# A layer with routed experts: the first column half of the output normalized ahead of the second, and normalized rows stored in the gather's order

### What does this kernel compute?

```python
x = x + gate_m * mixer(h, ...)
h = rms_norm(x, norm_ffn_g) * (1.0 + scale_f) + shift_f
# each token: the best of 4 groups, then its best 2 of 8 experts, with weights `combine`
for gi in range(N_GROUPS):
    a = jnp.einsum('nd,edf->nef', t, w_gate[gi])      # (1024 x 512) per expert
    u = jnp.einsum('nd,edf->nef', t, w_up[gi])
    hid = jax.nn.silu(a) * u * combine[:, gi, :, None]
    out = out + jnp.einsum('nef,efd->nd', hid, w_down[gi])
x = x + gate_f * out
return rms_norm(x, norm_final_g)
```

### What was edited?

The rows of the second norm are stored so that block `j` holds every eighth channel, side by side; VectorE reads `x_sb` with that stride when it normalizes them, and the gather takes contiguous columns. In the last quad the two scatters of the first column half come right behind that half's products, ahead of the products of the second half. VectorE multiplies that half by `final_g` before it scales the second half's `y`. The squares of the last norm go to other buffers, since `xn` holds these products by then. The final scaling of the first half is by one factor per row, by VectorE for row tile 0 and by ScalarE for row tile 1; the second half is done as whole rows were before.

```diff
+        xgT_flat = xgT.rearrange("p j s -> p (j s)")
+        square_out = [xgT_flat[:, 0:U], xgT_flat[:, U:2 * U], hid, ea]
...
             for t in range(TT):
-                sp.wait_ge(out_ready, t + 1)
+                sp.wait_ge(out_ready, 2 * t + 2)
                 sp.dma_start(out_rows[t], xn[:, t, :]).then_inc(out_written, 16)
...
-                        last = mm(ps_xy[:, j * P:(j + 1) * P], xn[:, t, j::KD], pick[:, t, :],
+                        last = mm(ps_xy[:, j * P:(j + 1) * P], xn[:, t, j * P:(j + 1) * P], pick[:, t, :],
                                   start=(t == 0), stop=(t == TT - 1))
...
                 for j in (2, 3):
                     last = expert_out(j, n, lambda k: last_w[n][:, k, j - 2, :])
                 last.then_inc(down_used, 1)
-            pe.wait_ge(placeT_ready, q + 2)
-            for n in range(2):
+                pe.wait_ge(placeT_ready, q + 2)
                 pe.wait_ge(y_ready, q + (n + 1))
                 for t in range(TT):
                     scatter(t, n, True).then_inc(acc_done, 1)
...
-                nc.scalar.activation(xn[:, t, cols], src, ACT.Square, scale=D ** -0.5,
+                dst = xn[:, t, cols] if which < 2 else square_out[2 * part + t]
+                nc.scalar.activation(dst, src, ACT.Square, scale=D ** -0.5,
                                      accum_out=mean_sq[:, which, t, part:part + 1]).then_inc(squares, 1)
...
                     half_norm(2, t, n)
+            act.wait_ge(gained, TT)
+            act.wait_ge(last_step, TT)
+            nc.scalar.activation(xn[:, TT - 1, 0:U], xn[:, TT - 1, 0:U], ACT.Copy,
+                                 scale=inv_rms[:, 2, TT - 1:TT]).then_inc(out_ready, 1)
...
-                ts(xn[:, t, :], x_sb[:, t, :], inv_rms[:, which, t:t + 1], None, ALU.mult).then_inc(xn_ready, 1)
+                if which == 0:
+                    ts(xn[:, t, :], x_sb[:, t, :], inv_rms[:, 0, t:t + 1], None, ALU.mult).then_inc(xn_ready, 1)
+                else:
+                    ts(xn[:, t, :].rearrange("p (j q) -> p j q", j=KD),
+                       x_sb[:, t, :].rearrange("p (q j) -> p j q", j=KD),
+                       inv_rms[:, 1, t:t + 1], None, ALU.mult).then_inc(xn_ready, 1)
...
             for n in range(2):
                 cols = slice(n * U, (n + 1) * U)
+                if n == 1:
+                    for t in range(TT):
+                        dve.wait_ge(squares, 4 * TT + 2 * t + 1)
+                        tt(xn[:, t, 0:U], acc[:, t, 0:U], final_g[:, 0:U], ALU.mult).then_inc(gained, 1)
                 dve.wait_ge(down_used, q * KF + (3 + n))
                 tt(y_sb[:, cols], ps_xy[:, cols], gate_ffn[:, cols], ALU.mult).then_inc(y_ready, 1)
...
-                stt(xn[:, t, :], acc[:, t, :], inv_rms[:, 2, t:t + 1], final_g[:, :],
+                stt(xn[:, t, U:D], acc[:, t, U:D], inv_rms[:, 2, t:t + 1], final_g[:, U:D],
                     ALU.mult, ALU.mult).then_inc(out_ready, 1)
+                if t < TT - 1:
+                    dve.wait_ge(gained, t + 1)
+                    ts(xn[:, t, 0:U], xn[:, t, 0:U], inv_rms[:, 2, t:t + 1], None,
+                       ALU.mult).then_inc(out_ready, 1)
```

More of the change, by code:

```diff
@@ L330, in hybrid_retention_moe_layer @@
         out_ready = sem("out_ready")
+        gained = sem("gained")
         block = ctx.enter_context(nc.Block())
```

### What does the profiler show before the change?

One profiled execution on the slowest core, in us unless ns is written; L12 is line 12 of the kernel. 1 busy time (PEld: TensorE's weight loads), 2 busy tenths in 40 slices (PEclk: granted clock), 3 DMA queues, 4 the chain that ended last, 5 costly groups with the idle time before them and its releaser, 6 DMA issues.

```text
span 675.3 us, 6553 instructions
## 1 busy us (share of the span) xinstructions
PE 521.1 (77%) x2683; PEld 263.9 (39%) x2683; DVE 198.2 (29%) x332; ACT 62.3 (9%) x130; POOL 12.9 (2%) x56
## 2 busy tenths in 40 slices
PE   2899999999997995794676769567775965776484
PEld 0454788558454461261152116114311611431121
DVE  1055647784856322011101202111120202112012
ACT  3131010120131110010000001000000100001002
POOL 3020000000001000000000000000000000000000
PEclk9779999996998999698779669877966987896887
DMA  9999894885479499999999999999999999999991
GB/s 306 389 304 386 317 346 160 312 309 234 182 308 381 167 425 421 409 423 424 421 421 422 423 417 423 423 423 421 423 422 418 424 422 423 421 422 423 422 397 76
DMA packets 53840, 247.93 MB, mean 367 GB/s; under 512 B 5667, under 2 KB 5691, under 8 KB 29758
## 3 DMA queue, kind: packets, MB, share of 16 engines
q1 hardware_dynamic: 53822, 247.68, 91.7%
HBM read 246.63 MB, written 1.05 MB: 367 GB/s over the span
## 4 chain that ended last, share of the span: by engine, by line
PE 55%; DMA 38%; DVE 2%; SPq 2%; issue 1%; ACT 1%; DVEq 0%; ACTq 0%
DMA ring<-in_expert_w_up 34%; PE ps L754 11%; PE ps L741 9%; PE ps L555 9%; PE ps L568 6%; PE ps L655 4%; PE ps L781 4%; PE ps L747 3%; DMA ring<-in_ada_w 3%; PE ps L545 2%; DMA arena<-in_expert_w_down 2%; PE ps L530 1%; SPq L440 1%; DVE arena L1383 1%; PE ps L706 1%
## 5 line engine op out<-in xcount | busy, mean ns | idle before, releaser
L754 PE MATMUL ps<-ring,arena 128*32 128x512 f32 x768 | 154.9, 783 | 84.2 <-issue 55.1
L754 PEld LDWEIGHTS ps<-ring,arena 128*32 128x32 f32 x768 | 42.2, 138 | 192.8 <-issue 192.7
L781 PE MATMUL ps<-late_gate,arena 128*32 128x512 f32 x480 | 70.0, 736 | 39.1 <-DMA late_gate<-in_expert_w_down 31.0
L754 PE MATMUL ps<-arena 128*32 128x512 f32 x256 | 70.5, 706 | 0.0
L741 PEld LDWEIGHTS ps<-arena,xn 128*128 128x128 f32 x256 | 61.6, 335 | 6.6 <-issue 6.1
L741 PE MATMUL ps<-arena,xn 128*128 128x128 f32 x256 | 63.1, 409 | 0.4 <-DVE arena L1323 0.4
L555 PE MATMUL ps<-ring,late_gate 128*128 128x512 f32 x128 | 58.3, 612 | 1.7 <-ACT late_gate L921 1.7
L781 PEld LDWEIGHTS ps<-late_gate,arena 128*32 128x32 f32 x480 | 19.5, 131 | 84.0 <-issue 82.4
L568 PE MATMUL ps<-late_gate,ring 128*128 128x256 f32 x192 | 41.9, 379 | 0.0
L1379 DVE TENSOR_TENSOR arena<-ps,gate_ffn 128x1024 f32<-128x1024 f32 x7 | 8.6, 1225 | 102.7 <-PE ps L781 102.7
L1366 DVE TENSOR_SCALAR arena<-arena 128x512 f32<-128x512 f32 x8 | 3.4, 427 | 119.7 <-ACT arena L1002 119.7
(11 more groups left out here) (222 smaller groups left out, 338.0 us busy)
## 6 DMA issues: line engine op xcount, KB each, us to landing
ring<-in_expert_w_up SPq DMA_DIRECT2D x32, 2048.0 KB, 32.4
late_gate<-in_expert_w_down SPq DMA_DIRECT2D x30, 2048.0 KB, 14.5
ring<-in_expert_w_gate SPq DMA_DIRECT2D x16, 2048.0 KB, 17.5
arena<-in_expert_w_gate SPq DMA_DIRECT2D x16, 2048.0 KB, 21.9
ring<-in_ada_w SPq DMA_DIRECT2D x12, 2048.0 KB, 12.2
ring<-in_w_in SPq DMA_DIRECT2D x7, 2048.0 KB, 11.6
ring<-in_w_out SPq DMA_DIRECT2D x2, 2048.0 KB, 9.7
ring<-in_expert_w_down SPq DMA_DIRECT2D x4, 512.0 KB, 16.2
```

The source lines that it names most:

```text
L754: last = mm(dst[SLOTS * k:SLOTS * (k + 1), :], xgT[:, j, SLOTS * k:SLOTS * (k + 1)], w[2 * h + k // 2][:, k % 2, jj, :], start=(j == 0), s ...
L781: last = mm(ps_xy[SLOTS * k:SLOTS * (k + 1), n * 512:(n + 1) * 512], hidT[:, j, SLOTS * k:SLOTS * (k + 1)], w(k), start=(j == 0), stop=(j ...
```

### How long did it take before?

| what | before |
|---|---|
| median of 3 runs | 673.89 us (671.95 to 676.18) |
| the profiled execution | 677.04 us, span 675.3 us |
| TensorE busy | 521.1 us (77%) |
| VectorE, ScalarE busy | 198.2 us (29%), 62.3 us (9%) |
| read from memory | 246.63 MB, 367 GB/s over the span |
| transfers' share, 320 to 600 us | 1.01 of the 16 engines, 421 to 422 GB/s |
| mean granted TensorE clock | 0.867 of full speed |

### Did it help?

New time over old: 0.9939, so faster.

| | before | with the change |
|---|---|---|
| median of 11 runs each | 676.18 us (671.95 to 679.68) | 671.02 us (669.62 to 674.04) |
| ratio to before | | 0.9939, 95% interval 0.9917 to 0.9961 |
| the profiled execution, and its span | 677.04 us, 675.3 us | 671.8 us, 670.0 us |

The ratio is 4.1 us of 676.18 us (2.6 to 5.6 us by the interval): faster, by about half of the 7.6 us that the prediction counted. (The median of before stood at 673.89 us of 3 runs when the prediction was made.) One execution of the changed kernel in the later runs, 801.1 us at a mean granted clock of 0.56, and one of before, 682.81 us, are left out of the ratios.

What follows compares the result with a forecast made beforehand. Expert-weight transfers were taken to bound the kernel from about 230 to 660 us, so gains come only ahead and behind: 673.9 - 3.2 - 4.4 = 666.3 us, range 663.5 to 670.0.

Steps and rivals of the forecast that it cites:

- the 7.6 us that the prediction counted: Whole kernel: 3.2 us saved ahead of the expert-weight transfers and 4.4 us behind them, taken from 673.9 us.
- 3.2 us gained ahead of the stream of expert weights: Ahead of the expert-weight transfers: first gather 3.7 us shorter, strided first row 0.5 us longer, net about 3.2 us.
- 4.4 us behind it: Behind the expert-weight transfers: last row ready at about 667.8 us instead of 672.2, or 2.5 us saved at low pace.
- The stream bounds the middle: From about 230 to 660 us: expert-weight transfers at about 422 GB/s set the time; TensorE savings there are worth nothing.
- First gather from 7.9 to 4.2 us: First gather, ahead of the stream: contiguous tiles run at 8 instructions in 1.04 us, saving 3.7 us on the path.
- The strided row costs 0.5 us: First normalized row, ahead of the gather: strided VectorE read grows from 0.75 to 1.22 us, delaying the residual step.
- The end gains 4.4 us: After the last weights: faster matmuls, earlier scatters and halved VectorE work ready the last row 4.4 us sooner.
- 1.7 us for a faster clock in the last 16 matmuls: At the end: first half's scatter fills TensorE's 3.41 us idle gap; 16 matmuls take 1.93 us, not 3.64.
- 2.7 us for the reordering behind them: Behind the last matmuls: second-half scatters follow at once, row 0's square waits less, its VectorE work halves; 2.7 us saved.

### Why was the prediction half right: the clock?

The prediction was 666.3 us (663.5 to 670.0), from 3.2 us gained ahead of the stream of expert weights and 4.4 us behind it. Measured was 671.02 us, a ratio of 0.9939: 4.1 us less by the ratio, and 1.0 us over the range. The kernel before measured 676.18 us in the same runs, 2.3 us above the median that the prediction subtracted from (673.89 us); at the ratio that median would become 669.8 us, inside the range. So on which side of the bound the time fell was in part chance. That only about half of the 7.6 us came was not: the interval is 2.6 to 5.6 us.

**The main cause.** Both gains are there in the traces, and each was priced at a level of TensorE's clock that its stretch did not have, or had only in some runs. The first gather was priced at the full clock, 4.2 us, and ran mostly at half: 5.36 to 6.75 us in three traces. The old end, from the last weights' matmuls to the end of the span, was priced from a trace at half clock, 14.58 us, and ran at full clock in two of three traces: 11.85 and 11.86 us.

**The stream bounds the middle: right.** The prediction said that between the two ends the transfers of the expert weights set the time, and TensorE time saved there is worth nothing. From the first reload of a weight buffer behind the first gather to the last weights' matmuls it took 432.0 to 433.6 us in all eight traces (before, the change twice, each half of the change alone, and three with added matmuls), though with contiguous rows seven gathers there became 4 us shorter each. The four traces with contiguous rows have 432.0 to 432.4 us, the four with strided ones 432.5 to 433.6: about 0.8 us, which the prediction had not counted. A part of it fits a thin place near 280 us that all four strided traces show and only one of the four contiguous ones: the loads issued so far run out as the next ones are issued, and the transfers fall from about 422 GB/s to between 205 and 307 for a slice of 0.4 us or more. By those slices it costs an estimated 0.1 to 0.6 us in a trace. That link was read from the traces and not tried alone.

**First gather from 7.9 to 4.2 us: this step failed.** The step took the pace of 8 instructions in 1.04 us from an earlier stage. The gather took 6.75 us, and so 1.2 us were gained up to the first reload where 3.7 were counted. The pace came from 128-column matmuls that ran at a clock of 1.00, while the clock stood at 0.50 through 6 us of the first gather, after TensorE had worked 1.98 of 5 us beside the routing on VectorE. With three extra matmuls of 512 columns in that idle time the clock held, the gather took 3.84 us, and the first reload was issued 7.69 us after the gather's start instead of 10.60 (before: 11.77). That stands in the trace; the timed runs with the extra matmuls, 671.47 us, do not show it beside the 671.02 us of the change.

The same matmuls in the kernel before changed nothing (7.91 us, 11.77 us), because the strided load gives 0.25 us per instruction at 0.50 as at 1.00. The loads themselves show it. With the stride their median is 337 ns in the old first gather, mostly at 0.50, and 336 ns in a later gather at 1.00; side by side it is 333 ns in the new first gather, mostly at 0.50, and 192 ns in a later one at 1.00. So the old gather showed no sign of its clock, and the new one became sensitive to it: contiguous, it takes 0.12 us per instruction at 1.00 (3.84 us over 32) and over 0.21 at 0.50 (6.75 us over 32, of which the last few ran at the higher clock).

The Trainium skill, TensorE: Matmul & The Clock Gate, Part 1, says that the throttled state is the default and that activity releases it. The contiguous first gather agrees, with 0.50 behind the idle time and 1.00 once the extra matmuls filled it. Not every row does: behind the same matmuls the clock fell to 0.50 within the strided gather, in which matmuls followed one another without idle time.

The Trainium skill, SBUF — State Buffer, section on Door 1 (the DMA port swizzle), says that each access that crosses to a new 16-byte line pays a penalty. The loads at the full clock agree: 336 ns with a step of 32 bytes, 192 ns side by side. At 0.50 the two differ by only 4 ns (337 and 333).

**The strided row costs 0.5 us: right.** VectorE took 1.19 us in place of 0.75 for the first row, which it now reads with a stride, and the residual step behind it waited. From that row's start to the first gather it is 19.1 to 19.2 us in the four traces with this row and 18.7 to 18.8 in the other four, 0.4 us more.

**The end gains 4.4 us: the mechanism was right, its price not.** The step counted 1.7 us for a faster clock in the last 16 matmuls, once the first half's scatter fills TensorE's wait for the last weights, and 2.7 us for the reordering behind them. Against the trace that the prediction was made from, the last row is ready 4.3 us sooner and the span ends 3.8 us sooner (10.77 for 14.58 us; the output transfers, issued closer together, took 0.45 us more). But that trace's execution took 677.04 us, 3.2 us more than the 673.89 us from which its gain was taken off, and the low clock of its old end was one of two outcomes: with the old end unchanged, other traces took 11.85 and 11.86 us, at full clock behind the same 3.4 us of idle time. With matmuls added to that idle time the old end took 11.79 us in its trace, yet the timed runs gained only 0.7 us (interval -1.4 to 2.8 us), so the slow end was probably there in only some of the runs of before; the interval does not settle in how many. At equal clock the reordering is worth 11.8 - 10.7 = 1.1 us, and the clock the other 2.7 us (14.58 to 11.85): the two terms came out nearly the other way round, as the clock also slowed the four scatters (eight instructions, 4.79 us against 3.70). The new end also fills the gap with useful scatters, and showed the full clock in all four of its traces (10.7 to 10.8 us).

**The sum, put right.** Ahead: 1.2, 1.4 and 2.6 us sooner in the three traces with contiguous rows and no added work, less 0.4 us for the strided row: 0.8 to 2.2 us where 3.2 were counted. In the stream: about 0.8 us. Behind: 1.1 us, or 3.8 in a run whose old end was slow, where 4.4 were counted. That is 2.7 to 6.8 us, against 4.1 and 4.9 us in two sets of runs. The stored order alone measured 1.8 us (-0.4 to 4.1) and the new end alone 2.1 us (-0.2 to 4.4), which fits but is too coarse to split further. How often the old end was slow, and what sets how long the gather stays at 0.50, stays open.

### What carries over to other kernels?

Before pricing a shortened TensorE stage, read the granted clock of that very stretch, and what the engine did just ahead of it: a row from elsewhere at 1.00 does not price a stage that begins at 0.50. Here the strided loads set the pace and hid the clock; once they were mended, the clock became the next limit. Work in the idle time ahead then took the gather from 6.75 to 3.84 us in a trace, a gain that the timed runs have yet to show. A stretch behind an idle time can have either clock from run to run, so one trace does not tell what it costs; take a second trace of the same instructions before counting the difference as a gain.

### What was not expected of the hardware?

- The strided gather ran at 0.25 us per instruction at granted clocks of 0.50 and 1.00 alike (7.9 us of the first gather, 7.8 us of the later ones), and the contiguous one nearly doubled its pace between the two levels.
- A contiguous load of the stationary operand took 333 ns in the first gather, mostly at 0.50, and 192 ns at 1.00; a strided one took 337 and 336 ns. At the lower level the contiguous order of the rows gained the loads almost nothing.
- With the same instructions and the same idle time of 3.4 us ahead, the last 16 matmuls took 3.64 us in one trace and 1.92 us in two others.
- The clock fell in the middle of a strided gather in which matmuls followed one another without idle time (0.70, then 0.50), though three full-width matmuls ran shortly ahead of it; through the contiguous gather behind the same matmuls it held at 1.00.
